# A decoder layer on eight cores: gate sums packed into two banks, head 0's softmax by bank, and two low parts moved

## The chip, the cores and the metric

The kernel runs on all 8 cores of one Trainium2 chip, two dies of four cores. Each core computes 128 of the 1024 tokens of one layer; there is no exchange between cores. The time is the device time in microseconds of the slowest core. Each core has five engines that run their own instruction streams and meet at semaphores: TensorE (PE, its weight loads shown as PEld), VectorE (DVE), ScalarE (ACT), GpSimd (POOL) and SyncE (SP), which issues nearly all DMAs.

## The reference, cut to what matters

```
h = rms_norm(x); z = h @ w_in              -> retention q, k, v, gate; latent c_q, c_kv; rotary key
o_r = retention(rope(q), rope(k), v)       -> group norm, silu gate
y_m = softmax over 1024 keys, 8 heads      -> latent attention (rank 128)
x1 = x + rms_norm([y_r, y_m] @ w_o)
f  = (gelu(conv3(h @ w_gate)) * conv3(h @ w_up)) @ w_down      D_FF = 2816 = 22 slices of 128
x2 = x1 + rms_norm(f)
e  = (p @ w_ple) * sigmoid(x2 @ w_ple_gate + b)                 1024 x 1024
out = x2 + rms_norm(e)
```

All inputs are f32. The attention for a core's 128 queries runs over all 1024 keys with a mask.

## The kernel before, in words

Everything is written out by hand: each engine has one Python function that emits its stream in order, and semaphores (`s.name`) tie the streams. The order of the work is the order of the code and of a few tables. Weights arrive as 98 units of 128x1024 in a ring of 15 slots; SyncE sends for a unit once its slot's last reader is done.

Large products are split in three passes of a faster format: a high part (ScalarE, `part_hi`, a rounded copy) and a low part (VectorE, `part_lo`, what rounding lost) of the weights, and the same of the activations. `PASSES` is (high, high), (high activation, low weight), (low, high).

**Attention.** For each head n, `score(n)` on TensorE fills two banks of 512 columns (2 and 3 for odd n, 0 and 1 for even n). VectorE's `top(n)` takes the negated maximum of 1024 columns, ScalarE's `softmax(n)` the exponential with its sum, VectorE's `invert(n)` the reciprocal, GpSimd multiplies. `score(n)` waits for `exp_done` of head n - 2, whose banks it takes. Ahead of head 0's maximum VectorE makes the padded queries `q_pad` (L1247, two products of 64 rows, one for each head of a pair). TensorE needs both (`q_ready`, 2) in `score_slots(0)` (L1651), the first key-query products of the retention, which stand between `score(1)` and `score(2)`.

**Feed-forward.** Slice j: gate and up products (L1573), VectorE's `norm_up` (L1375), ScalarE's `tap` (L1004), VectorE's `convolve` (L1388), ScalarE's `gelu` (L1011), VectorE's `multiply` (L1403 to L1406: the high half `f_hi`, then the low half `f_ready`), and three slices later the down product (L1865), six matmuls of 512 columns into banks 4 and 5. The table `PARTS_IN` says after which slice's steps a matrix row's high and low parts are made. Rows 0 to 21 are those of the down matrix, rows 22 to 29 those of the gate matrix.

**Tail.** After the last down product: ScalarE squares both halves of f with their sums (L1024), VectorE multiplies by the gain (L1429) and adds up the total (L1423), GpSimd takes the power (L739), VectorE adds `x2` in four quarters of columns (L1434), TensorE transposes each (L1894, `turn_x2`) into banks 0 and 1, ScalarE and VectorE split it into high and low (L1031, L1439). Then 96 gate products of 256 columns (L1898): for k = 0 to 5 all four quarters q of each pass, and for the last two k quarter by quarter, so that sigmoid (L1037), product (L1457) and squares (L1041) can follow a quarter. Gate sums of quarter q lie in bank 4 + q and begin with a bias product of one row (L1906). Banks 4 and 5 are those that f lies in, so biases 0 and 1 wait for `f_gained` and `f_sq`. Idle-work (`keep_warm`, L1579) is matmuls whose result nobody reads.

Of the kernel before, what the change touches and what calls it, by code (L numbers as in the profile page):

```python
# [19 lines left out]
P = 128  # L20
BANK = 512
# [8 lines left out]
ROPE_DIM = 32  # L30
# [9 lines left out]
F_WAIT = 4  # L40
# [68 lines left out]
PARTS_IN.update({16: (15, 16), 17: (17,), 18: (18, 19), 19: (20,), 20: (21,), 21: ()})  # L109
F_SLOTS = 6  # L110
# [123 lines left out]
def place(nc, ctx, io):  # L234
# [86 lines left out]
    m.bias = late("bias_rows", COLS)  # L321
# [39 lines left out]
    m.neg_top, m.total, m.inverse = (late(n, HEADS + 1) for n in ("neg_top", "total", "inverse"))  # L361

# [107 lines left out]
    s.score_done = sem("score_done")  # L470
    s.top_ready = sem("top_ready")
# [97 lines left out]

def halves(ap):  # L570

    return ap[:, 0:2 * OWN].rearrange("p (z n) -> p z n", z=2)
# [7 lines left out]
def sync_program(sp, m):  # L580
# [66 lines left out]
    for u in range(BASE_SLOTS, UNITS):  # L647
        if u == U_UV + RING:

            for g in range(KEPT_ROWS):  # L650
                sp.dma_start(m.row_gains[:, g, :], io.row_gains[g].partition_broadcast(P)).then_inc(s.row_gains_in, 16)
            for q in range(QUARTERS):
                sp.dma_start(m.bias[q * ROPE_DIM:q * ROPE_DIM + 1, :], io.bias[q:q + 1, :]).then_inc(s.row_gains_in, 16)
        unit(u)
# [6 lines left out]
def pool_program(pool, m):  # L661
# [79 lines left out]
    pool.wait_ge(s.row_gains_in, 16 * (KEPT_ROWS + QUARTERS))  # L741
# [8 lines left out]
def scalar_program(act, m):  # L750
# [262 lines left out]
    for j in range(FF_TILES):  # L1013
        for i in PARTS_IN.get(j, ())[0:1]:
            part_hi(i)
        tap(j)
        gelu(j)
        for i in PARTS_IN.get(j, ())[1:2]:
            part_hi(i)
    for i in range(FF_TILES, FF_TILES + 3):  # L1020
        part_hi(i)
# [3 lines left out]
    part_hi(FF_TILES + 3)  # L1025
    for i in range(QUARTERS):
        if i == 2:
            for n in range(FF_TILES + 4, FF_TILES + KD):
                part_hi(n)
        act.wait_ge(s.x2_turned, i + 1)  # L1030
        act.activation(quarter(m.x2_T[0], i), ps[:, i % 2, 0:COLS].rearrange("p (k n) -> p k n", k=2), ACT.Copy).then_inc(s.x2_hi, 1)  # L1031
    own(act.activation(m.lat_junk[:, 0:1], m.ones[:, 0:1], ACT.Sigmoid))

    def sigmoid(i):

        act.wait_ge(s.gate_done, i + 1)
        act.activation(column_block(m.sig, i), ps[:, 4 + i, 0:COLS], ACT.Sigmoid).then_inc(s.sig_done, 1)  # L1037
# [15 lines left out]
def vector_program(dve, m):  # L1053
# [191 lines left out]
    for z in range(2):  # L1245
        rows = slice(z * HEAD_DIM, (z + 1) * HEAD_DIM)
        dve.tensor_tensor(m.q_pad[rows, :, z, :], m.q_cos[rows], inner[rows], ALU.mult).then_inc(s.q_ready, 1)  # L1247

# [39 lines left out]
    def top(n):  # L1288
        rows = P if n < HEADS else HEADS * HALO
        bank = 2 * (n % 2)  # L1290
        dve.wait_ge(s.score_done, n + 1)
        dve.tensor_reduce(m.neg_top[0:rows, n:n + 1], ps[0:rows, bank:bank + 2, :].rearrange("p a n -> p (a n)"), AX, ALU.max,
                          negate=True).then_inc(s.top_ready, 1)

    def invert(n):
        rows = P if n < HEADS else HEADS * HALO
        dve.wait_ge(s.exp_done, n + 1)
        dve.reciprocal(m.inverse[0:rows, n:n + 1], m.total[0:rows, n:n + 1]).then_inc(s.inv_ready, 1)  # L1298
# [8 lines left out]
    early = {1: [lambda: mask_sT(0)], 2: [lambda: mask_sT(1)],  # L1307
# [100 lines left out]
    for j in range(FF_TILES):  # L1408
        norm_up(j)
        for i in PARTS_IN.get(j, ())[0:1]:  # L1410
            part_lo(i)
        convolve(j)
        multiply(j)
        for i in PARTS_IN.get(j, ())[1:2]:
            part_lo(i)
    part_lo(FF_TILES)
# [3 lines left out]
    dve.wait_ge(s.row_gains_in, 16 * (KEPT_ROWS + QUARTERS))  # L1420
# [24 lines left out]
    part_lo(FF_TILES + 2)  # L1445
    add_x2(3)
    x2_lo(1)
    part_lo(FF_TILES + 3)
    x2_lo(2)
    part_lo(FF_TILES + 4)  # L1450
    x2_lo(3)
    for i in range(FF_TILES + 5, FF_TILES + KD):
        part_lo(i)
# [19 lines left out]
def tensor_program(pe, m):  # L1473
# [102 lines left out]
    def keep_warm(count):  # L1576

        for _ in range(count):
            pe.matmul(ps[:, 7, 0:P], m.ones, m.ones, start=True, stop=True)  # L1579
# [126 lines left out]
    def score(n):  # L1706

        rows = P if n < HEADS else HEADS * HALO
        if n < HEADS:
            lat, rotary = [part[:, n, HALO:OWN] for part in m.q_lat], m.qp_rows[:, n, HALO:OWN]  # L1710
        else:
            lat, rotary = m.q_lat_halo, m.qp_halo
        if n >= 2:
            pe.wait_ge(s.exp_done, n - 1)
        if n == 1:
            pe.wait_ge(s.silu_done, 2)
        if n == HEADS:
            pe.wait_ge(s.halo_hi, 2)
            pe.wait_ge(s.halo_lo, 1)
        for c in range(SEQ // BANK):  # L1720
            out = ps[0:rows, 2 * (n % 2) + c, :]
            cols = slice(c * BANK, (c + 1) * BANK)
            pe.matmul(out, rotary, m.pe_T[:, cols], start=True, stop=False)  # L1723
            if n == HEADS:
                pe.matmul(out, m.identR[:, 0:rows], m.mask[:, SEQ_MASK + c * BANK:SEQ_MASK + (c + 1) * BANK], start=False, stop=False)
            elif (c + 1) * BANK == SEQ:
                pe.matmul(out[:, BANK - SEQ_MASK:BANK], m.identR, m.mask[:, 0:SEQ_MASK], start=False, stop=False)
            for a, b in PASSES:
                last = pe.matmul(out, lat[a], m.lat_T[b][:, cols], start=False, stop=(a == 1))  # L1729
        last.then_inc(s.score_done, 1)  # L1730
# [166 lines left out]
    def gate(k, q, a, b):  # L1897
        return pe.matmul(ps[:, 4 + q, 0:COLS], m.x2_T[a][:, k, :], column_block(m.parts[b][(FF_TILES + k) % PARTS], q),  # L1898
                         start=False, stop=(k == KD - 1 and a == 1))
# [4 lines left out]
    def add_bias(q):  # L1904
        row = slice(q * ROPE_DIM, q * ROPE_DIM + 1)
        pe.matmul(ps[:, 4 + q, 0:COLS], m.ones[row, :], m.bias[row, :], start=True, stop=False)  # L1906
# [21 lines left out]
    for q in range(QUARTERS):  # L1928
        for k in range(KD - GATE_TAIL, KD):
# [117 lines left out]
```

## Time and profile before

| | us |
|---|---|
| median of 2 runs | 355.92 (355.46 to 356.38) |
| the profiled execution | 355.62 |
| its span, slowest core (core 6) | 354.1 |
| spans of cores 0 to 7 | 352.4, 353.1, 353.4, 353.9, 353.2, 353.7, 354.1, 351.1 |
| TensorE busy | 341.7 (97%) |
| VectorE busy | 215.4 (61%) |
| ScalarE busy | 156.7 (44%) |
| GpSimd busy | 68.8 (19%) |
| chain that ended last | PE 81%, DVE 6%, issue 5%, DMA 3%, ACT 2% |

The profiled execution's time holds 1.5 us beyond the span of its slowest core. Times within the profile are counted from the span's start. A row of a timeline merges instructions of one kind: its length is from the first start to the last end. Neighbouring instructions overlap by some 0.1 us in such rows, because the next is issued while the last drains. The idle time in brackets stands ahead of the row's first instruction, with the work that ended it.

### The profile page before, as it was taken

Reading aid. Unit: us, or ns where it says so; the run is one execution under the profiler, and the core shown is the slowest. Engines: PE = TensorE matmul, PEld = TensorE weight load, DVE = VectorE, ACT = ScalarE, POOL = GpSimd, SP = SyncE. Lnnn points to the kernel's source line nnn. Section 1 sums busy time; section 2 is a strip of 40 time slices with the busy share of each in tenths; the row PEclk is TensorE's granted clock in tenths of the full one; section 3 lists DMA queues with packets and bytes.
Section 4 is the critical chain, followed back from the end, with each engine's and each line's share of the span. In section 5 each row is a group of like instructions: output and inputs, shape, how many; then the busy total and the mean of one; then the engine's idle time right before and its main releaser. Section 6 shows DMA issues by size and latency. Waiting matters only on the chain.

```text
span 354.1 us, 7414 instructions; the slowest of 8 cores (351.1 to 354.1 us)
## 1 busy us (share of the span) xinstructions
PE 341.7 (97%) x2422; PEld 311.8 (88%) x2422; DVE 215.4 (61%) x471; ACT 156.7 (44%) x326; POOL 68.8 (19%) x105
## 2 busy tenths in 40 slices
PE   6999999999999999999999999999999999999992
PEld 6899899999898999868879997999999999998692
DVE  0699894447313335874667036488876677876864
ACT  3556722433402234754564115555544344554643
POOL 2233675506324260031212000000000000000003
PEclk9899999999999999999999999999999999999698
DMA  5999699332000199980000079999999999993001
GB/s 159 288 315 315 184 319 323 136 118 100 23 0 0 33 280 325 330 299 2 0 4 2 0 241 314 335 284 317 313 326 310 320 316 319 314 327 132 2 1 59
DMA packets 20061, 68.92 MB, mean 195 GB/s; under 512 B 2228, under 2 KB 3640, under 8 KB 20024
## 3 DMA queue, kind: packets, MB, share of 16 engines
q1 hardware_dynamic: 19448, 67.58, 59.7%
q10 hardware_dynamic: 576, 0.87, 0.9%
q8 instruction: 20, 0.33, 0.4%
q14 instruction: 17, 0.14, 0.2%
HBM read 67.92 MB, written 0.52 MB: 193 GB/s over the span
## 4 chain that ended last, share of the span: by engine, by line
PE 81%; DVE 6%; issue 5%; DMA 3%; ACT 2%; SPq 1%; DVEq 0%; POOLq 0%; POOL 0%; ACTq 0%
PE banks L1573 27%; PE banks L1490 22%; PE banks L1865 7%; PE banks L1772 4%; PE banks L1898 3%; PE banks L1754 3%; DMA w_raw<-in_w_kvl 3%; PE banks L1729 3%; PE banks L1739 2%; PE banks L1547 1%; PE banks L1723 1%; PE banks L1843 1%; PE banks L1631 1%; DVE rope_cos L1097 1%; DVE part L1379 1%
## 5 line engine op out<-in xcount | busy, mean ns | idle before, releaser
L1573 PEld LDWEIGHTS banks<-h_own,unit_slot 128*128 128x128 f32 x864 | 100.8, 190 | 2.1 <-issue 0.4
L1573 PE MATMUL banks<-h_own,unit_slot 128*128 128x130 f32 x864 | 102.0, 275 | 0.1
L1490 PE MATMUL banks<-w_kvl,x_part 128*128 128x336 f32 (+1 forms) x504 | 94.1, 346 | 1.8 <-ACT w_kvl L757 1.6
L1490 PEld LDWEIGHTS banks<-w_kvl,x_part 128*128 128x128 f32 x504 | 84.2, 191 | 10.4 <-issue 2.7
L1004 ACT ACTIVATE conv_acc<-up_normed,gains 128x128 f32<-128x128 f32 x44 | 19.4, 487 | 27.7 <-DVE up_normed L1375 27.6
L1865 PE MATMUL banks<-part,ffn_inner 128*128 128x512 f32 x88 | 27.8, 405 | 0.0
L1388 DVE SCALAR_TENSOR_TENSOR conv_acc<-up_normed,gains,conv_acc 128x128 f32<-128x128 f32 x88 | 25.1, 346 | 2.2 <-ACT conv_acc L1004 2.1
L1119 DVE SCALAR_TENSOR_TENSOR rope_products<-banks,rstd_x,rope_cos 128x512 f32<-128x512 f32 x8 | 6.0, 750 | 31.8 <-PE banks L1490 31.3
L788 ACT ACTIVATE lat_raw<-banks,rstd_x 128x160 f32<-128x160 f32 x8 | 3.1, 392 | 47.2 <-PE banks L1490 47.2
L739 POOL TENSOR_TENSOR rstd_row<-total_row,neghalf 128x1 f32<-128x1 f32 x2 | 1.1, 554 | 113.5 <-DVE total_row L1423 113.5
L1060 DVE SCALAR_TENSOR_TENSOR w_kvl<-w_raw,w_kvl 128x592 fp32r<-128x592 f32 x16 | 14.6, 926 | 12.0 <-ACT w_kvl L757 12.0
L730 POOL TENSOR_SCALAR probs<-probs,inverse 128x1024 f32<-128x1024 f32 (+1 forms) x9 | 10.1, 1124 | 53.1 <-DVE inverse L1298 53.1
L995 ACT ACTIVATE part<-unit_slot 128x1024 fp32r<-128x1024 f32 x18 | 18.4, 1042 | 0.0
L1865 PEld LDWEIGHTS banks<-part,ffn_inner 128*128 128x128 f32 x88 | 15.9, 188 | 2.7
L1011 ACT ACTIVATE gelu<-conv_acc 128x128 f32<-128x128 f32 x22 | 6.8, 310 | 22.6 <-DVE conv_acc L1388 22.6
L1865 PE MATMUL banks<-part_rows,ffn_inner 128*128 128x512 f32 x44 | 16.1, 407 | 0.0
L1375 DVE TENSOR_TENSOR up_normed<-banks,norm_own 128x260 f32<-128x260 f32 x22 | 9.4, 426 | 10.8 <-PE banks L1573 10.6
L1304 DVE TENSOR_TENSOR probs_T<-banks,probs_T 128x512 fp32r<-128x512 f32 x16 | 10.3, 685 | 9.0 <-ACT probs_T L929 9.0
L1379 DVE TENSOR_TENSOR part<-unit_slot,part 128x1024 fp32r<-128x1024 f32 x13 | 15.7, 1217 | 0.0
L1772 PE MATMUL banks<-mix,unit_slot 128*128 128x130 f32 x128 | 15.3, 276 | 0.0
L1772 PEld LDWEIGHTS banks<-mix,unit_slot 128*128 128x128 f32 x128 | 14.7, 190 | 0.2 <-issue 0.2
L1379 DVE TENSOR_TENSOR part<-unit_slot,part_rows 128x1024 fp32r<-128x1024 f32 x12 | 14.6, 1216 | 0.0
(229 smaller groups left out, 558.4 us busy)
## 6 DMA issues: line engine op xcount, KB each, us to landing
unit_slot<-in_units SPq DMA_DIRECT2D x98, 512.0 KB, 7.7
w_raw<-in_w_kvl SPq DMA_DIRECT2D x7, 596.0 KB, 12.8
x_row<-in_x_rows SPq DMA_DIRECT2D x8, 512.0 KB, 8.2
x_raw<-in_x_turned SPq DMA_DIRECT2D x6, 512.0 KB, 6.1
row_gains<-in_row_gains SPq DMA_DIRECT2D x2, 512.0 KB
mask_raw<-in_masks SPq DMA_DIRECT2D x1, 640.0 KB, 6.4
consts<-in_consts SPq DMA_DIRECT2D x1, 582.0 KB, 11.4
x_own<-in_x_own SPq DMA_DIRECT2D x1, 520.0 KB, 10.6
```

Of the source, the lines that this page charges most:

```text
L995: act.activation(m.parts[0][i % PARTS], m.slots[u % RING], ACT.Copy).then_inc(s.part_hi, 1)
L1004: act.activation(m.acc[:, j % 2, i, :], m.up[:, j % 2, i, HALO:OWN], ACT.Identity, scale=m.gains[:, C_TAP2 + c:C_TAP2 + c + 1], bias=m.gai ...
L1060: dve.scalar_tensor_tensor(m.w[1][:, k, cols], m.w_raw[:, k, cols], m.w_in[:, k, 0:1], m.w[0][:, k, cols].bitcast(F32), ALU.mult, ALU.subt ...
L1379: dve.tensor_tensor(m.parts[1][i % PARTS], m.slots[MOVING[i] % RING], m.parts[0][i % PARTS].bitcast(F32), ALU.subtract).then_inc(s.part_lo, 1)
L1388: return dve.scalar_tensor_tensor(acc, z[:, i, HALO - back:OWN - back], m.gains[:, tap + c:tap + c + 1], acc, ALU.mult, ALU.add)
L1490: last = pe.matmul(out, m.x[xi][t][:, k, :], m.w[wi][:, k, a:b], start=(k == 0 and xi + wi == 0), stop=(k == KD - 1 and (xi, wi) == end))
L1573: last = pe.matmul(out, w[:, k, :], acts[:, k, :], start=(k == 0), stop=(k == KD - 1))
L1729: last = pe.matmul(out, lat[a], m.lat_T[b][:, cols], start=False, stop=(a == 1))
L1754: last = pe.matmul(ps[:, 6, 0:2 * P], m.lat_parts[a][:, t, :], m.prob_T[b][:, t, :, :], start=(t == 0 and a + b == 0), stop=(t == TILES - ...
L1772: return pe.matmul(ps[:, MIX_BANKS[b // 2], (b % 2) * OWN:(b % 2 + 1) * OWN], w[:, k * P:(k + 1) * P], m.mix[:, k, :], start=(k == 0 and b ...
L1865: last = pe.matmul(ps[:, 4 + c, :], m.f[a][:, j % F_SLOTS, :], column_half(m.parts[b][j % PARTS], c), start=(j == 0 and a + b == 0), stop= ...
L1898: return pe.matmul(ps[:, 4 + q, 0:COLS], m.x2_T[a][:, k, :], column_block(m.parts[b][(FF_TILES + k) % PARTS], q), start=False, stop=(k == ...
```

## The change

1. `gate_bank`: the gate sums of quarters 0 and 2 lie in the two halves of bank 6, of quarters 1 and 3 in those of bank 7. The bias comes as two rows of 512 columns, and both bias products stand right behind the last down product, ahead of the idle-work, of which there is half as much. In the last two k, quarters 2 and 3 wait for the sigmoids of quarters 0 and 1. Each k waits for the high part first and for the low part at its second pass.
2. `HIGH_IN` and `LOW_IN`: the high part of row 22 moves into slice 20, its low part into slice 21, between `norm_up` and `convolve`; high part 24 moves behind the squares of f, and parts 25 to 29 are spread otherwise between the copies of x2. The second low half of x2 is taken ahead of the fourth x2.
3. Head 0: maximum and exponential by bank, then a minimum of the two negated maxima and a sum of the two totals; `score(2)` waits by bank. The second product of padded queries stands behind head 0's maximum.

```diff
-F_WAIT = 4
+F_WAIT = 2
+HIGH_IN = dict(PARTS_IN)
+HIGH_IN[20] = (21, 22)
+LOW_IN = dict(PARTS_IN)
+LOW_IN[21] = (22,)
...
+def gate_bank(ps, q):
+    return ps[:, 6 + q % 2, (q // 2) * COLS:(q // 2 + 1) * COLS]
...
+        if n == 0:
+            for c in range(2):
+                act.activation(column_half(m.prob[:, 0, :], c), ps[:, c, :], ACT.Exp, bias=m.neg_top[:, 0:1],
+                               accum_out=m.half_total[:, c:c + 1]).then_inc(s.exp_done if c else s.exp_half, 1)
+            return
...
-    for i in range(FF_TILES, FF_TILES + 3):
-        part_hi(i)
+    part_hi(FF_TILES + 1)
...
-    part_hi(FF_TILES + 3)
+    part_hi(FF_TILES + 2)
     for i in range(QUARTERS):
         if i == 2:
-            for n in range(FF_TILES + 4, FF_TILES + KD):
-                part_hi(n)
+            part_hi(FF_TILES + 3)
+            part_hi(FF_TILES + 4)
+        if i == 3:
+            part_hi(FF_TILES + 5)
...
+        if n == 0:
+            dve.wait_ge(s.score_half, 1)
+            dve.tensor_reduce(m.half_top[:, 0:1], ps[:, 0, :], AX, ALU.max, negate=True).then_inc(s.top_half, 1)
+            dve.wait_ge(s.score_done, 1)
+            dve.tensor_reduce(m.half_top[:, 1:2], ps[:, 1, :], AX, ALU.max, negate=True).then_inc(s.top_half, 1)
+            dve.wait_ge(s.top_half, 2)
+            dve.tensor_tensor(m.neg_top[:, 0:1], m.half_top[:, 0:1], m.half_top[:, 1:2], ALU.min).then_inc(s.top_ready, 1)
+            return
...
-        if n >= 2:
+        if n > 2:
             pe.wait_ge(s.exp_done, n - 1)
...
+            if n == 2:
+                pe.wait_ge(s.exp_done if c else s.exp_half, 1)
...
-    keep_warm(F_WAIT)
-    pe.wait_ge(s.row_gains_in, 16 * (KEPT_ROWS + QUARTERS))
-    add_bias(2)
-    add_bias(3)
+    def add_bias(h):
+        row = slice(h * ROPE_DIM, h * ROPE_DIM + 1)
+        pe.matmul(ps[:, 6 + h, :], m.ones[row, :], m.bias[row, :], start=True, stop=False, skip_group_check=True)
+
+    pe.wait_ge(s.row_gains_in, 16 * (KEPT_ROWS + 2))
+    pe.wait_ge(s.up_normed, FF_TILES)
+    add_bias(0)
+    add_bias(1)
+    keep_warm(F_WAIT, bank=0)
     for q in range(2):
-        pe.wait_ge(s.f_gained, q + 1)
-        pe.wait_ge(s.f_sq, q + 1)
-        add_bias(q)
         turn_x2(q)
...
-        gate_parts(k)
+        pe.wait_ge(s.part_hi, FF_TILES + k + 1)
         for a, b in PASSES:
+            if b == 1:
+                gate_parts(k)
...
     for q in range(QUARTERS):
+        if q >= 2:
+            pe.wait_ge(s.sig_done, q - 1)
```

VectorE around head 0's maximum, before: `q_pad` are the padded queries, `neg_top` the maxima of heads 0 and 1, `s_T` the masked key-query products.

```order
L1242 TENSOR_TENSOR q_cos<-q_cos,q_sin 128x520
L1247 TENSOR_TENSOR q_pad<-q_cos,consts 64x4x130 x2
L1292 TENSOR_REDUCE neg_top<-banks 128x1 x2
L1298 RECIPROCAL inverse<-total 128x1
L1209 TENSOR_TENSOR s_T<-banks,consts 128x2x130 x2
```

The same place in the changed kernel.

```order
L1264 TENSOR_TENSOR q_cos<-q_cos,q_sin 128x520
L1270 TENSOR_TENSOR q_pad<-q_cos,consts 64x4x130
L1319 TENSOR_REDUCE half_top<-banks 128x1
L1321 TENSOR_REDUCE half_top<-banks 128x1
L1323 TENSOR_TENSOR neg_top<-half_top 128x1
L1270 TENSOR_TENSOR q_pad<-q_cos,consts 64x4x130
L1326 TENSOR_REDUCE neg_top<-banks 128x1
L1333 TENSOR_TENSOR total<-half_total 128x1
L1334 RECIPROCAL inverse<-total 128x1
L1231 TENSOR_TENSOR s_T<-banks,consts 128x2x130 x2
```

The second product of padded queries has moved behind head 0's maximum, which is now three instructions, and an addition stands ahead of the reciprocal.

VectorE from slice 21 to the first x2, before: `part` rows are low parts, `conv_acc` the convolution, `ffn_gained` f times its gain.

```order
L1375 TENSOR_TENSOR up_normed<-banks,norm_own 128x260
L1388 SCALAR_TENSOR_TENSOR conv_acc<-up_normed,gains,conv_acc 128x128 x4
L1403 TENSOR_TENSOR ffn_inner_109<-gelu,conv_acc 128x128
L1404 TENSOR_TENSOR ffn_inner<-gelu,conv_acc 128x128
L1406 TENSOR_TENSOR ffn_inner_110<-ffn_inner,ffn_inner_109 128x128
L1379 TENSOR_TENSOR part_122<-unit_slot,part_115 128x1024
L1379 TENSOR_TENSOR part_123<-unit_slot,part_116 128x1024
L1429 TENSOR_TENSOR ffn_gained<-banks,row_gains 128x512
L1423 TENSOR_SCALAR total_row<-sum_f 128x1
```

The same place in the changed kernel.

```order
L1411 TENSOR_TENSOR up_normed<-banks,norm_own 128x260
L1415 TENSOR_TENSOR part_124<-unit_slot,part_117 128x1024
L1424 SCALAR_TENSOR_TENSOR conv_acc<-up_normed,gains,conv_acc 128x128 x4
L1439 TENSOR_TENSOR ffn_inner_111<-gelu,conv_acc 128x128
L1440 TENSOR_TENSOR ffn_inner<-gelu,conv_acc 128x128
L1442 TENSOR_TENSOR ffn_inner_112<-ffn_inner,ffn_inner_111 128x128
L1415 TENSOR_TENSOR part_125<-unit_slot,part_118 128x1024
L1464 TENSOR_TENSOR ffn_gained<-banks,row_gains 128x512
L1458 TENSOR_SCALAR total_row<-sum_f 128x1
```

One low part of the two that stood behind the slice stands inside it, ahead of the convolution.

TensorE after the last down product, before: `bias_rows` are the bias products, `consts,x` the transposes of x2, `part,x_T` the gate products.

```order
L1579 MATMUL banks<-ones 128x128 x4
L1906 MATMUL banks<-bias_rows,ones 128x256 x3
L1894 MATMUL banks<-consts,x_128 128x128 x2
L1906 MATMUL banks<-bias_rows,ones 128x256
L1894 MATMUL banks<-consts,x_128 128x128 x2
```

The same place in the changed kernel.

```order
L1946 MATMUL banks<-bias_rows,ones 128x512 x2
L1615 MATMUL banks<-ones 128x128 x2
L1934 MATMUL banks<-consts,x_130 128x128 x4
L1938 MATMUL banks<-part_117,x_T_133 128x256 x4
L1938 MATMUL banks<-part_124,x_T_133 128x256 x4
```

Both biases stand ahead of the idle-work, and nothing is left between the two pairs of transposes. Each of these bias, idle-work and full-precision products is two records in a timeline.

## Rows read from the trace of the kernel before

**Rows 1.** The list of cores.

```profile
core 6: 354.1 us, clock 0.982
core 7: 351.1 us, clock 0.989
```

**Rows 2.** Timeline of core 6 around head 0: start, length, engine, instructions.

```profile
147.43 1.42 DVE L1247 TENSOR_TENSOR q_pad<-q_cos,consts 64x520 f32<-64x520 f32 x2 [0.53 <-DVE q_cos L1242]
147.43 0.85 PE L1729 MATMUL banks<-lat_T,q_lat 128*128 128x512 f32 x3
...
148.88 1.23 DVE L1292 TENSOR_REDUCE neg_top<-banks 128x1 f32<-128x1024 f32 x1
...
150.17 0.72 PE L1651 MATMUL banks<-q_pad,k_T 64*128 64x130 f32 x8
150.20 1.11 ACT L918 ACTIVATE probs<-banks,neg_top 128x1024 f32<-128x1024 f32 x1 [1.90 <-DVE neg_top L1292]
...
151.55 0.47 PE L1723 MATMUL banks<-pe_T,qp_rows 128*128 128x512 f32 x1 [0.66 <-ACT probs L918]
```

**Rows 3.** Timeline of core 6, VectorE, slice 21 to the first x2.

```profile
323.73 1.26 DVE L1388 SCALAR_TENSOR_TENSOR conv_acc<-up_normed,gains,conv_acc 128x128 f32<-128x128 f32 x4 [0.75 <-ACT conv_acc L1004]
...
326.10 0.29 DVE L1406 TENSOR_TENSOR ffn_inner<-ffn_inner,ffn_inner 128x128 fp32r<-128x128 f32 x1 [0.17 <-DVE ffn_inner L1404]
326.30 2.36 DVE L1379 TENSOR_TENSOR part<-unit_slot,part 128x1024 fp32r<-128x1024 f32 x2
328.71 0.69 DVE L1429 TENSOR_TENSOR ffn_gained<-banks,row_gains 128x512 f32<-128x512 f32 x1
329.32 0.20 DVE L1423 TENSOR_SCALAR total_row<-sum_f 128x1 f32<-128x1 f32 x1
...
330.40 1.28 DVE L1434 SCALAR_TENSOR_TENSOR x<-ffn_gained,rstd_row,x_rows 128x256 f32<-128x256 f32 x3 [0.28 <-POOL rstd_row L739]
```

**Rows 4.** Timeline of core 6, ScalarE, behind slice 21.

```profile
325.10 2.94 ACT L995 ACTIVATE part<-unit_slot 128x1024 fp32r<-128x1024 f32 x3
327.94 0.58 ACT L1024 ACTIVATE ple_sigmoid<-banks 128x512 f32<-128x512 f32 x1
328.42 0.19 ACT L1024 ACTIVATION_READ_ACCUMULATOR ple_sigmoid<-banks 128x1 f32 x1
```

**Rows 5.** Timeline of core 6, TensorE, last down product to the first gates.

```profile
326.46 0.39 PE L1865 MATMUL banks<-part,ffn_inner 128*128 128x512 f32 x1
...
327.85 1.05 PE L1579 MATMUL banks<-ones 128*128 128x128 f32 x8
328.83 1.49 PE L1906 MATMUL banks<-bias_rows,ones 1*128 1x256 f32 x6
331.03 0.66 PE L1894 MATMUL banks<-consts,x 128*128 128x128 f32 x2 [0.71 <-DVE x L1434]
...
333.11 5.17 PE L1898 MATMUL banks<-part,x_T 128*128 128x256 f32 x24
```

**Rows 6.** Granted clock (third value) by stretch: two of core 6, then two of core 4.

```profile
330.00:331.00 1.00, 0.33 (x2) 0.97 0.06 16
337.00:338.00 1.00, 1.00 (x8) 0.62 0.00 0
...
332.00:333.00 1.00, 1.00 (x6) 0.75 0.06 16
335.00:336.00 1.00, 1.00 (x7) 0.55 0.00 0
```

**Rows 7.** Two sigmoids of core 6, then T and the last sigmoid of core 7.

```profile
346.09 0.38 ACT L1037 ACTIVATE ple_sigmoid<-banks 128x256 f32<-128x256 f32 x1 [0.33 <-PE banks L1898]
...
347.51 0.38 ACT L1037 ACTIVATE ple_sigmoid<-banks 128x256 f32<-128x256 f32 x1
...
330.33 0.41 PE L1894 MATMUL banks<-consts,x 128*128 128x128 f32 x2 [0.70 <-DVE x L1434]
344.64 0.38 ACT L1037 ACTIVATE ple_sigmoid<-banks 128x256 f32<-128x256 f32 x1
```

More of the change, by code:

```diff
@@ L320, in place @@
     at_start()
-    m.bias = late("bias_rows", COLS)
+    m.bias = late("bias_rows", BANK)
     both = taken[0]
@@ L361, in place @@
     m.neg_top, m.total, m.inverse = (late(n, HEADS + 1) for n in ("neg_top", "total", "inverse"))
+    m.half_top, m.half_total = late("half_top", 2), late("half_total", 2)
     at_start(both)
@@ L470, in place @@
     s.score_done = sem("score_done")
+    s.score_half = sem("score_half")
+    s.top_half = sem("top_half")
+    s.exp_half = sem("exp_half")
     s.top_ready = sem("top_ready")
@@ L651, in sync_program @@
                 sp.dma_start(m.row_gains[:, g, :], io.row_gains[g].partition_broadcast(P)).then_inc(s.row_gains_in, 16)
-            for q in range(QUARTERS):
-                sp.dma_start(m.bias[q * ROPE_DIM:q * ROPE_DIM + 1, :], io.bias[q:q + 1, :]).then_inc(s.row_gains_in, 16)
+            for h in range(2):
+                sp.dma_start(m.bias[h * ROPE_DIM:h * ROPE_DIM + 1, :], io.bias[h:h + 1, :]).then_inc(s.row_gains_in, 16)
         unit(u)
@@ L1013, in scalar_program @@
     for j in range(FF_TILES):
-        for i in PARTS_IN.get(j, ())[0:1]:
+        for i in HIGH_IN.get(j, ())[0:1]:
             part_hi(i)
@@ L1017, in scalar_program @@
         gelu(j)
-        for i in PARTS_IN.get(j, ())[1:2]:
+        for i in HIGH_IN.get(j, ())[1:2]:
             part_hi(i)
-    for i in range(FF_TILES, FF_TILES + 3):
-        part_hi(i)
+    part_hi(FF_TILES + 1)
     for c in range(2):
@@ L1297, in invert @@
         dve.wait_ge(s.exp_done, n + 1)
+        if n == 0:
+            own(dve.tensor_tensor(m.total[:, 0:1], m.half_total[:, 0:1], m.half_total[:, 1:2], ALU.add))
         dve.reciprocal(m.inverse[0:rows, n:n + 1], m.total[0:rows, n:n + 1]).then_inc(s.inv_ready, 1)
@@ L1409, in vector_program @@
         norm_up(j)
-        for i in PARTS_IN.get(j, ())[0:1]:
+        for i in LOW_IN.get(j, ())[0:1]:
             part_lo(i)
@@ L1450, in vector_program @@
     part_lo(FF_TILES + 4)
+    part_lo(FF_TILES + 5)
     x2_lo(3)
-    for i in range(FF_TILES + 5, FF_TILES + KD):
+    for i in range(FF_TILES + 6, FF_TILES + KD):
         part_lo(i)
@@ L1574, in project, with keep_warm @@
         last.then_inc(s.unit_done, 1)
-    def keep_warm(count):
+    def keep_warm(count, bank=7):
         for _ in range(count):
-            pe.matmul(ps[:, 7, 0:P], m.ones, m.ones, start=True, stop=True)
+            pe.matmul(ps[:, bank, 0:P], m.ones, m.ones, start=True, stop=True)
     pe.wait_ge(s.filled, 1)
@@ L1729, in score @@
                 last = pe.matmul(out, lat[a], m.lat_T[b][:, cols], start=False, stop=(a == 1))
+            if n == 0 and c == 0:
+                last.then_inc(s.score_half, 1)
         last.then_inc(s.score_done, 1)
@@ L1897, in gate @@
     def gate(k, q, a, b):
-        return pe.matmul(ps[:, 4 + q, 0:COLS], m.x2_T[a][:, k, :], column_block(m.parts[b][(FF_TILES + k) % PARTS], q),
-                         start=False, stop=(k == KD - 1 and a == 1))
+        return pe.matmul(gate_bank(ps, q), m.x2_T[a][:, k, :], column_block(m.parts[b][(FF_TILES + k) % PARTS], q),
+                         start=False, stop=(k == KD - 1 and a == 1), skip_group_check=True)
     def gate_parts(k):
         pe.wait_ge(s.part_lo, FF_TILES + k + 1)
-    def add_bias(q):
-        row = slice(q * ROPE_DIM, q * ROPE_DIM + 1)
-        pe.matmul(ps[:, 4 + q, 0:COLS], m.ones[row, :], m.bias[row, :], start=True, stop=False)
-    keep_warm(F_WAIT)
-    pe.wait_ge(s.row_gains_in, 16 * (KEPT_ROWS + QUARTERS))
-    add_bias(2)
-    add_bias(3)
+    def add_bias(h):
[6 more added lines that the diff above has]
+    keep_warm(F_WAIT, bank=0)
     for q in range(2):
-        pe.wait_ge(s.f_gained, q + 1)
-        pe.wait_ge(s.f_sq, q + 1)
-        add_bias(q)
         turn_x2(q)
@@ L2028 @@
     shared["row_gains"] = np.stack([a[n][0] for n in ("g_post_ffn", "g_post_ple")])
-    shared["bias"] = a["b_ple_gate"][0].reshape(QUARTERS, COLS)
+    shared["bias"] = a["b_ple_gate"][0].reshape(2, 2, COLS).transpose(1, 0, 2).reshape(2, BANK)
     cores = [core_inputs(a, core, shared) for core in range(CORES)]
```

18 lines of the change are left out of this document (10 added, 8 removed).

## The prediction, written before the changed kernel ran

> **What bounds the kernel.** Read first the list of cores, then the chain, then the timeline of the three stretches that the diff touches, each with its engines side by side, and last the granted clock. The time is that of the slowest core: core 6 spans 354.1 us, core 7 only 351.1 [rows 1]. TensorE carries the chain, and it waits for another engine in only two places that the change reaches. The first is head 0. TensorE has finished the scores of heads 0 and 1 and the first key-query products (L1651, until 150.89), and stands 0.66 us until ScalarE's exponential of head 0 frees the banks; it starts head 2 at 151.55 [rows 2]. That exponential started at 150.20, after a maximum over 1024 columns of 1.23 us, which itself started at 148.88, behind two products of padded queries (L1247, 1.42 us), although the scores lay ready at 148.28 [rows 2]. The second place is the end of the feed-forward part: after the last down product TensorE fills time with idle-work and three bias products, and stands 0.71 us until VectorE's first x2 (L1434) at 330.40 lets it transpose at 331.03 [rows 3, 5]. Call that moment T.
>
> What follows T hangs on TensorE's clock. On core 6 it falls from 2.4 to 1.2 GHz at about 330.94 (mean 0.97 in 330 to 331) and comes back at about 337.76 (0.62 in 337 to 338): 6.8 us. On core 4 it is low for 3.4 us, from 332.5 (0.75) to 335.9 (0.55) [rows 6]; on core 7 never. These stand for the others: cores 1, 3 and 5 read like core 6, core 2 like core 4, core 0 like core 7. From T to the last sigmoid core 6 takes 347.51 - 331.03 = 16.48 us, core 7 344.64 - 330.33 = 14.31 [rows 4, 5, 7]. So the low clock is worth 2.2 us on the core that sets the time. Engines' busy shares tell nothing of this: TensorE reads busy all through the low stretch.
>
> **Head 0.** One product of padded queries now stands ahead of the maximum, one behind. Two take 1.42, so one takes 0.71 [rows 2]. The maximum of bank 0 starts at 148.18. A reduction of 512 columns has no row; bounds are the 128x512 product out of a bank (0.69, and 0.61 from its start to the next instruction's [rows 3]) and half of 1.23; I take the product, since the width is the same. Bank 1: 148.79 to 149.48 (its scores end 148.28). The minimum of the two waits for that write (0.17, the idle between two dependent VectorE instructions [rows 3]) and costs about the 0.20 of the equally tiny L1423: 149.85, against 150.11 before. ScalarE then does two exponentials of 512 columns, 0.48 each plus 0.19 to read the sum (the squares L1024, 0.58 long with the read 0.48 behind their start, are that size [rows 4]): bank 0 is free at 150.61, bank 1 at 151.18, against 151.40 (151.31, when the exponential ends, and 0.09 more for the read of its sum). The second padded product ends near 150.5, so the key-query products, which need both and take 0.72 less an overlap of 0.07 with what follows, slide from 150.17 to 150.65 (0.15 to wake, as from 151.40 to 151.55 [rows 2]) and make room at 151.30. Head 2 needs only bank 0 then, and starts at 151.30 instead of 151.55. **Gain 0.25 us**, bounds 0 (the products come as late as the exponential did) and 0.66 (the whole wait). What is queued behind the second padded product on VectorE is the maximum of head 1, whose scores are done by then: it starts near 150.5, and the extra addition ahead of head 0's reciprocal (0.2 and its wait) comes after it; both are hidden, because TensorE spends 2.1 us on the scores of head 2 before it asks for either. It shows no further wait until T, so the gain travels.
>
> **Last slice.** The low part of matrix row 22 moves in front of slice 21's convolution, which on VectorE today starts after 0.75 us of idle (wait for ScalarE's tap) [rows 3]. Two low parts back to back take 2.36, so one occupies 1.14. It starts 0.08 ahead of the end of the normalisation, as two of 1.22 in 2.36 do, so the convolution slides by 1.14 - 0.75 - 0.08, about 0.3 (bounds 0.25 and 0.5). The low half of the inner row, done at 326.39, is done at 326.7; the last down product starts at 326.46 and needs it for its third matmul, at 326.93 [rows 3, 5]. Cost 0, with 0.2 in hand. The high part 22 on ScalarE stands behind slice 20's gelu, where ScalarE has only slice 21's tap to wait for, and its matrix row was sent for three slices earlier: 0.
>
> Behind the slice VectorE now owes one low part, not two: free at 327.7, not 328.7. ScalarE owes one high part of the three that take 2.94 [rows 4], so it squares the first half as soon as it is summed (327.4; sum out at 328.07), and the second when the down product ends (328.02 to 328.12; sum out at 328.79). The total (L1423) moves from 329.32 to 328.90. From there to the first x2 nothing changes (1.08), so T comes **0.42 us earlier**. Bounds: 0.3 (square of the second half late) and 1.0 (a whole low part; excluded, since the second sum lands at 328.8).
>
> **Bias.** All four bias products are now two of 512 columns, in banks 6 and 7, right behind the last down product; the fourth (L1906, at the low clock) no longer stands between the two pairs of transposes. On core 6 the first gate product started at T + 2.08 (333.11 [rows 5]). Now: two pairs of transposes at the low clock, 0.66 each, end at T + 1.32; the copy that the gate needs is done by then. So the gates start at T + 1.4. But this is time at the low clock, worth half. The 96 gate products take 0.213 each there (256 columns at 1.2 GHz) and 0.118 at the high one (six per 0.71, the spacing of the sigmoids [rows 7]). If the clock is back at T + 6.8, 25 are done by then instead of 21, and the remaining 71 instead of 75 save 0.47; of it I keep **0.40**, as cores whose clock falls a little later paid less for that bias. Bounds: 0.2 and 0.7.
>
> **Last quarter.** Quarters 2 and 3 share banks 6 and 7 with quarters 0 and 1 and wait for their sigmoids. A sigmoid takes 0.38 and starts 0.10 after its quarter; a quarter takes 0.71 [rows 7]. The next-but-one quarter would like to start 0.54 after its predecessor's last result; 0.10 + 0.38 + about 0.15 to wake = 0.63, and the weights can't be fetched ahead, about 0.08. **Cost 0.17**, bounds 0 and 0.35.
>
> The Trainium skill's page "PSUM — Partial Sum Buffer" (section on bank collisions) says that TensorE may not write a bank that ScalarE reads, by whatever address. With four banks that rule asked for nothing here; with two it makes these two waits, and the sum without it would be 0.17 lower.
>
> Sum: 0.25 + 0.42 + 0.40 - 0.17 = **0.90 us**. The profiled execution took 355.62 (span 354.1 and 1.5 around it); it becomes 354.72. The median of the two timed runs, 355.92, is 0.30 above it, so the forecast is **355.0**.
>
> **Rivals.**
> (a) *The low stretch becomes short everywhere.* On cores 2 and 4 it lasted 3.4 us, and there the gates ran through nearly all of it. They start earlier now, so more cores may return after 3.4. If the slowest core has 3.4 at the latest place (T + 1.5 to T + 4.9), 16 gates are done at the low clock, and the end lies 1.27 instead of 0.40 nearer to T: 355.62 - (0.25 + 0.42 + 1.27 - 0.17) + 0.30 = 354.15, or 353.4 with an earlier place. Against: it takes all eight.
> (b) *The clock holds on all cores.* Then the tail is core 7's 14.31 less about 0.7 for the fourth bias and 0.5 for low parts that come sooner: T + 13.1, 3.4 nearer to T than core 6's 16.48, so 355.62 - 0.67 - 3.4 + 0.3 = 351.9. Against it: before, TensorE stood 0.71 us ahead of T and six of eight cores fell. Now its filler is shorter: from 327.85, two bias products (4 records of 512 columns, 0.23 each as in the down product, where six take 327.85 - 326.46) and half of the 1.05 us of idle-work end at 329.3, and it stands until T at 330.61, 1.3 us. The Trainium skill's "TensorE: Matmul & The Clock Gate" (section Why this matters for your kernels) holds that only long gaps between bursts bring half clock; by that rule this rival is the forecast, but the rows contradict it.
> (c) *Nothing gained.* Padded queries as late as the exponential (0), the total bound by the second square, fall a little later on the slowest core: 355.6 to 356.1. The change then doesn't do what it says.
> (d) *Slower.* The longer stand (1.3 for 0.71 us) and the thin bias work ahead of it keep the clock low half as long again as the longest stretch seen, 10.2 us, on the slowest core: the clock back at T + 10.7, 43 gates at the low rate, end 1.4 later than today relative to T. 355.62 + 1.4 - 0.67 + 0.17 + 0.3 = 356.8. It decides once the stretch passes about 8.5 us. Against: on all six cores it ended once the gates had run without a break.
>
> **Numbers.** Forecast 0.60, (a) 0.17, (b) 0.04, (c) 0.12, (d) 0.07. Range 353.3 to 356.1: it takes in (a), (c) and the bounds of the terms, and leaves out (b) and (d). A change of under 2% (7.1 us) can't be told from none by the verdict: faster by more 0.01, within 0.98, slower 0.01, for no case reaches 7 us.
>
> **What would show it.** Head 2's first score follows the first key-query products without a wait for ScalarE's exponential (if it waits, (c)), and those products start 0.4 us after head 1's scores end. The total of the squares comes 1.05 us after TensorE's last down product is issued, not 1.47. The wait before the first x2 transposes reads 1.2 to 1.3 us. Gates start at T + 1.3 to 1.4 at the low clock. Clock: 6.8 us low on at least one of the slowest cores; 3.4 at most says (a), 10 says (d). Waits of 0.1 to 0.2 us for a sigmoid in the last quarters. A wait of TensorE inside the last down product would make the slice's cost wrong.

## The result and the profile after

The changed kernel took **353.77 us** (median of 11 runs, 353.13 to 354.9) against 355.91 for the kernel before in the same comparison: ratio 0.9943, 95% interval 0.9927 to 0.9958, so 1.5 to 2.6 us less. The forecast was 355.0 in a range of 353.3 to 356.1. The time lies inside the range, but the gain is twice the 0.9 us that the sum gave. In some executions some of the cores show a much lower granted clock and take about 20 us longer (374 to 376 us for the kernel before); the ratios are of executions without that, and a core without it is called undisturbed.

The profiled execution took 354.29 us. The list of cores (compare [rows 1]) and the busy line:

```profile
core 0: 352.7 us, clock 0.981
core 1: 350.1 us, clock 0.984
core 7: 348.7 us, clock 0.995
```

```profile
PE 338.7 (96%) x2414; PEld 309.5 (88%) x2414; DVE 215.4 (61%) x474; ACT 157.1 (45%) x328; POOL 67.9 (19%) x105
```

VectorE's work is the same to 0.1 us. TensorE is busy 3 us less, 341.7 before: part of its work ran at the higher clock, and two idle-work matmuls are gone.

**Head 0.** The timeline of core 0, the slowest now (compare [rows 2]; this core reaches head 0 1.05 us later than core 6 did before):

```profile
148.47 0.69 DVE L1270 TENSOR_TENSOR q_pad<-q_cos,consts 64x520 f32<-64x520 f32 x1 [0.53 <-DVE q_cos L1264]
149.09 0.67 DVE L1319 TENSOR_REDUCE half_top<-banks 128x1 f32<-128x512 f32 x1
149.69 0.67 DVE L1321 TENSOR_REDUCE half_top<-banks 128x1 f32<-128x512 f32 x1
150.46 0.16 DVE L1323 TENSOR_TENSOR neg_top<-half_top 128x1 f32<-128x1 f32 x1
150.66 0.70 DVE L1270 TENSOR_TENSOR q_pad<-q_cos,consts 64x520 f32<-64x520 f32 x1
...
150.72 0.69 ACT L934 ACTIVATE probs<-banks,neg_top 128x512 f32<-128x512 f32 x1 [1.37 <-DVE neg_top L1323]
151.50 0.72 PE L1687 MATMUL banks<-q_pad,k_T 64*128 64x130 f32 x8 [0.21 <-DVE q_pad L1270]
152.15 0.50 PE L1761 MATMUL banks<-pe_T,qp_rows 128*128 128x512 f32 x1
```

TensorE's wait has changed its source and its size: 0.66 us for ScalarE's exponential became 0.21 for the second padded product, and head 2 (152.15) follows without another. From the last L1723 row of head 1 to the first of head 2 (L1761 now) it was 2.50 to 2.52 us on all eight cores and is 2.06 to 2.08: **0.45 us gained**.

**The end of the feed-forward part.** The timeline of the same core (compare [rows 3 to 5]):

```profile
327.14 1.22 DVE L1415 TENSOR_TENSOR part<-unit_slot,part 128x1024 fp32r<-128x1024 f32 x1
328.86 0.69 DVE L1464 TENSOR_TENSOR ffn_gained<-banks,row_gains 128x512 f32<-128x512 f32 x1 [0.50 <-ACT ple_sigmoid L1042]
329.56 0.21 DVE L1458 TENSOR_SCALAR total_row<-sum_f 128x1 f32<-128x1 f32 x1
...
330.65 1.28 DVE L1469 SCALAR_TENSOR_TENSOR x<-ffn_gained,rstd_row,x_rows 128x256 f32<-128x256 f32 x3 [0.27 <-POOL rstd_row L753]
```

```profile
328.28 0.40 PE L1905 MATMUL banks<-part,ffn_inner 128*128 128x512 f32 x1
328.61 1.13 PE L1946 MATMUL banks<-bias_rows,ones 1*128 1x512 f32 x4
329.66 0.71 PE L1615 MATMUL banks<-ones 128*128 128x128 f32 x4
331.28 0.81 PE L1934 MATMUL banks<-consts,x 128*128 128x128 f32 x4 [0.91 <-DVE x L1469]
332.32 4.61 PE L1938 MATMUL banks<-part,x_T 128*128 128x256 f32 x24 [0.23 <-ACT x_T L1051]
```

VectorE is free at 328.36 and now itself waits 0.50 us, for ScalarE's squares. From the start of the last down record to T it was 3.41 us and is 3.00: **0.41 us gained**. TensorE stands 0.91 us ahead of T.

**The clock behind T.** Granted clock (third value) of core 0, then of core 4 (compare [rows 6]):

```profile
332.00:333.00 1.00, 0.77 (x5) 0.83 0.00 0
333.00:334.00 1.00, 1.00 (x7) 0.50 0.06 16
...
336.00:337.00 1.00, 1.00 (x11) 0.97 0.00 0
```

```profile
330.00:331.00 1.00, 0.94 (x4) 0.56 0.00 0
...
333.00:334.00 1.00, 1.00 (x8) 0.73 0.00 0
```

Both are at 1.2 GHz for 3.4 us, core 4 from T on, core 0 from T + 1.4 on. So are cores 2, 3 and 5. Cores 1, 6 and 7 never are. No core shows 6.8 us, where four did before (cores 1, 3, 5 and 6). From T to the start of the last sigmoid core 0 takes 14.87 us, against core 6's 16.48 before. What follows the last sigmoid is 6.5 to 6.8 us in both kernels. But the tail alone doesn't decide which core is slowest: T lies between 328.56 and 331.28 us on the eight cores, further apart than their tails (13.33 to 14.87), and core 0 has both the latest T and the longest tail.

The sigmoids of core 0 (compare [rows 7]):

```profile
343.86 0.39 ACT L1059 ACTIVATE ple_sigmoid<-banks 128x256 f32<-128x256 f32 x1 [1.19 <-PE banks L1938]
344.57 0.38 ACT L1059 ACTIVATE ple_sigmoid<-banks 128x256 f32<-128x256 f32 x1 [0.32 <-PE banks L1938]
...
345.44 0.38 ACT L1059 ACTIVATE ple_sigmoid<-banks 128x256 f32<-128x256 f32 x1
```

0.71 us apart, then 0.87: quarter 2 waited for a sigmoid, and that costs 0.16.

### The profile page after: what moved, and what is told of

Same layout as the page of the kernel before. It is cut to its first block, busy times and chain, and to the rows that moved or that the text cites. A ratio compares the mean times of both kernels' runs of the same rounds, so it can differ in the third digit from the quotient of the medians.

```text
span 352.7 us, 7410 instructions; the slowest of 8 cores (348.7 to 352.7 us)
## 1 busy us (share of the span) xinstructions
PE 338.7 (96%) x2414; PEld 309.5 (88%) x2414; DVE 215.4 (61%) x474; ACT 157.1 (45%) x328; POOL 67.9 (19%) x105
## 4 chain that ended last, share of the span: by engine, by line
PE 90%; DVE 3%; DMA 2%; issue 2%; ACT 1%; DVEq 0%; POOLq 0%; POOL 0%; SPq 0%; ACTq 0%
PE banks L1526 30%; PE banks L1609 27%; PE banks L1905 8%; PE banks L1812 4%; PE banks L1794 3%; PE banks L1938 3%; PE banks L1767 3%; DMA x_second<-in_x_turned 2%; PE banks L1779 2%; PE banks L1583 1%; PE banks L1761 1%; PE banks L1883 1%; PE banks L1687 1%; PE banks L1667 1%; PE banks L1708 1%
## 5 line engine op out<-in xcount | busy, mean ns | idle before, releaser
L1415 DVE TENSOR_TENSOR part<-unit_slot,part_rows 128x1024 fp32r<-128x1024 f32 x12 | 14.5, 1216 | 0.1
```

The lines of the kernel that those rows point to most:

```text
L1415: dve.tensor_tensor(m.parts[1][i % PARTS], m.slots[MOVING[i] % RING], m.parts[0][i % PARTS].bitcast(F32), ALU.subtract).then_inc(s.part_lo, 1)
```

## The experiments

The first four ran on another chip, on which all cores' granted clock is lower in the dense part (mean 0.91 to 0.94); the kernel before takes 375.17 us there, so only ratios and pieces of the trace are compared with the other experiments, which ran on two chips at full clock.

**One part at a time** (each is the kernel before with the hunks of one part of the diff, and nothing of the other two).

```diff
+# e1_gate: gate_bank, two bias products, F_WAIT = 2, sigmoid waits
+# e2_parts: HIGH_IN, LOW_IN, high parts 24 to 29 spread, fourth x2 later
+# e3_head: maximum and exponential of head 0 by bank, q_pad around
```

> Only the gate sums in two banks and both biases at once; head 0 and the low parts as before. Theory A (the fourth bias stood between the two pairs of transposes and kept the gates back; with it gone the gates start 1.0 to 1.3 us after T and the low-clock stretch lasts at most 3.4 us on every core): from T to the last sigmoid 14.8 to 15.1 us on cores whose clock falls, none near 16.5; median 1.2 to 1.7 us under before. Rival B (the stretch is short by chance of the moment it began, or by the shift of T): some of the eight cores still read 6.8 us low and 16.4 us from T; median within 0.6 us of before.

> Only the high and low parts of the gate matrix in other places; biases, banks and head 0 as before. T comes 0.4 us nearer to the last down product (3.0 us instead of 3.4 from the start of its last record). Theory A: the low-clock stretches stay as before, 6.8 us on about half of the cores, 16.4 to 16.5 us from T to the last sigmoid there; median 0.3 to 0.6 us under before. Rival B (the earlier T and the earlier parts shorten the stretch): no core with 6.8 us; median 1.5 us or more under before.

> Only head 0's maximum and exponential by bank and the padded queries around them. From the start of head 0's scores to the start of head 2's 5.05 us instead of 5.50, and everything behind it 0.45 us earlier; the tail as before. Both theories: median 0.3 to 0.6 us under before. If the gain does not travel to the end: 0.

Banks and biases alone: ratio 0.9985 (0.9968 to 1.0003). Parts alone: 0.9959 (0.9939 to 0.9979). Head 0 alone: 0.9978 (0.9954 to 1.0003), 0.8 us of 375; on its cores 0 to 3 the piece from head 1 to head 2 takes 2.03 to 2.07 us against 2.48 to 2.53 with the old order (e1, e2), on cores 4 to 7 1.83 to 1.84 against 2.01 to 2.20, so on that chip half of the cores gain only 0.2. The three add to 2.9 us, with 0.7 to 0.9 of uncertainty on each, against 2.0 together, which is no contradiction. **Only the moved parts are told from nothing**, by 1.5 us, though their own path to T promised 0.42. The interval of the 1.5 goes from 0.8 to 2.3. Neither of the two theories for e2_parts came whole: one core was low for 6.8 us (16.46 us from T to the last sigmoid) and four for 3.4, where theory A had half the cores at 6.8 and rival B none. What else the parts brought shows on the core of the kernel before that never ran at the low clock, core 7, in the gate products on TensorE:

```profile
338.19 0.71 PE L1898 MATMUL banks<-part_rows,x_T 128*128 128x256 f32 x4 [0.32 <-DVE part L1379]
...
341.82 0.71 PE L1898 MATMUL banks<-part,x_T 128*128 128x256 f32 x4 [0.20 <-DVE part L1379]
```

TensorE stands twice for VectorE's low parts. Counted from start to start against the undisturbed rate, 0.118 us a product, the two cost 0.48 and 0.36 us. With the parts moved, the cores without a low clock have no such wait: 13.33 us from T to the last sigmoid in e2_parts, 13.34 in the changed kernel, 14.30 before. Core 6 had no such wait before, because its slow products gave VectorE the time.

With banks and biases alone the stand ahead of T is longest, and on core 5 the clock fell ahead of T. Its timeline, then its granted clock:

```profile
344.61 0.71 PE L1584 MATMUL banks<-ones 128*128 128x128 f32 x4
346.63 1.09 PE L1899 MATMUL banks<-consts,x 128*128 128x128 f32 x4 [1.30 <-DVE x L1439]
```

```profile
346.00:347.00 1.00, 0.37 (x2) 0.57 0.00 0
...
352.00:353.00 1.00, 1.00 (x7) 0.52 0.00 0
```

It was low for 6.8 us from T - 0.5 on, and took 16.02 us to the last sigmoid. So the long stretch, which theory A excluded, is possible with the new tail too.

**e4_fill6: the changed kernel without the stand ahead of T.**

```diff
-F_WAIT = 2
+F_WAIT = 6
```

> The changed kernel with six matmuls of idle-work ahead of T instead of two: 8 more records at 0.11 us, which end about where T lies, so that the stand of 0.91 us ahead of T goes to about 0. Theory A goes on: the clock falls because TensorE stands and does thin work ahead of T; filled, it falls on few cores or none, and those read 13.3 us from T to the last sigmoid; the time falls by up to 1.5 us against the changed kernel, if no core is left low, and by nothing if one is. Rival C (the one-row bias products and the transposes alone bring the fall): four or five of eight cores low as before, no gain; and 0.1 us lost where the filler runs past T.

Ratio 0.992 (0.9889 to 0.9952). TensorE on core 0:

```profile
347.38 1.60 PE L1615 MATMUL banks<-ones 128*128 128x128 f32 x12
348.99 0.81 PE L1934 MATMUL banks<-consts,x 128*128 128x128 f32 x4
350.03 3.09 PE L1938 MATMUL banks<-part,x_T 128*128 128x256 f32 x24 [0.23 <-ACT x_T L1051]
```

The wait is gone, and with it every low stretch behind T: all eight cores take 13.33 to 13.35 us to the last sigmoid. The first 24 gate products take 3.09 us instead of the 4.61 of core 0 in the changed kernel. The interval of the ratio overlaps that of the changed kernel (0.9927 to 0.9958), so the times alone don't show a gain over it.

**e5_after: the changed kernel again**, on a chip at full clock, as the measure for the next three (no edit).

> The changed kernel once more, for the same chip as its neighbours here and for eight more cores. Theory A (a low stretch that begins within about 0.7 us of T used to last 6.8 us, because the gates came 1.7 to 2.1 us after T; now they come after 1.04 and such a stretch ends after 3.4): cores with a stretch that begins 0 to 0.7 us after T read 3.4 us and 14.9 from T to the last sigmoid, those without 13.3. Rival B (chance alone): one to four of eight read 6.8 us and about 16.

353.44 us, ratio 0.9939 (0.992 to 0.9958). Five of eight cores were low, all for 3.4 us, three of them from T + 0.1 to T + 0.3 on, as theory A had it.

**e6_nogate: the changed kernel with the old banks and biases.**

```diff
-    return ps[:, 6 + q % 2, (q // 2) * COLS:(q // 2 + 1) * COLS]
+    return ps[:, 4 + q, 0:COLS]      # and the four bias products where they stood
```

> Head 0 and the low parts changed, biases and gate banks as before. Theory A: without a fall 13.3 us from T to the last sigmoid and with 3.4 us low 14.85, both as in the changed kernel, so that the new banks bring nothing to such cores; a stretch that begins less than 0.7 us behind T lasts 6.8 us and gives 16.5, and only there the two kernels differ. Median 0.3 to 1.0 us above the changed kernel of this call. Rival B: no difference of the medians beyond 0.3 us.

With the four bias products also come back the four idle-work matmuls and the wait for both parts ahead of each k. 353.72 us, ratio 0.9943 (0.9923 to 0.9963): the same as with the new banks, as rival B had it. Gates start at T + 1.16 instead of 1.04, no sigmoid is waited for (0.16), and the cores without a low clock take 13.32 to 13.34 us again. The new banks and biases brought nothing that can be measured here: what the missing fourth product gives, the sigmoid wait takes back.

**e7_best and e8_before_fill: idle-work in other places.** The first is the changed kernel with six idle-work matmuls ahead of T and 20 at the very start; the second is the kernel before with three more ahead of T.

```diff
-F_WAIT = 2          # e7_best
+F_WAIT = 6
-WARM_UP = 12
+WARM_UP = 20
...
+        if q == 0:           # e8_before_fill, behind the third bias
...
+            for _ in range(3):
+                pe.matmul(ps[:, 0, 0:P], m.ones, m.ones, start=True, stop=True)
```

> The changed kernel with six matmuls of idle-work ahead of T, and 20 instead of 12 at the start of the kernel, where TensorE stands 0.6 to 4.2 us until the first weights are split. Tail as in e4_fill6: 13.3 us on every core. If the stand at the start costs clock too (theory A carried there), no core is low between its first product and 20 us, and the time is up to 1.7 us under the same tail with 12. If not, the start gains nothing, and cores whose weights come before 8.6 us lose up to 1 us; the slowest core decides.

> The kernel before with three matmuls of idle-work between the third bias and T, which fill its stand of 0.70 us; nothing else. If the stand is what brings the fall, whatever the order of biases: no or few cores low, 14.3 us from T to the last sigmoid, and the median 0.8 to 2 us under before. If the thin one-row products bring it: four or more cores low as before, no gain.

e7_best: **352.64 us**, ratio 0.9922 (0.9899 to 0.9946), no core low behind T (13.32 to 13.36 us). e8_before_fill: 354.56 us, ratio 0.9971 (0.9954 to 0.9987): three cores still low, each 3.4 us from T + 1.0 to T + 1.3 on, five not, at 14.30 to 14.33. So idle-work ahead of T is worth 1.0 us to the kernel before, without any of the change, but in that kernel it doesn't keep the clock up on all cores.

**e9_spacer and e10_before_again: what makes a stretch long?** The second is the kernel before, for eight more cores.

```diff
+        if q == 1:
+            pe.matmul(ps[:, 4, 0:COLS], m.ones[0:1, :], m.bias[0:1, 0:COLS], start=True, stop=True)
         turn_x2(q)
```

> The changed kernel with one more one-row product of 256 columns (into bank 4, read by nobody) between the first and the second pair of x2 transposes, where the kernel before had its fourth bias. So far every low-clock stretch that began up to 0.6 us after T lasted 6.8 us where a one-row product stood behind T (the kernel before, four cores; the low and high parts alone, one core) and 3.4 us where none did (the changed kernel, four cores). If that product is what makes the stretch long, at least one core that falls up to 0.6 us after T shows 6.8 us again and the slowest core takes 16.0 to 16.4 us from T to the last sigmoid: time about 1.5 us above the changed kernel, ratio near 0.998. If the product only costs its own time, early stretches stay at 3.4 us, the tail of a low core is 14.6 to 15.1 us, ratio 0.994 to 0.995. If no core falls early the run does not tell.

> The kernel before, once more, for eight more cores. If long stretches belong to this kernel's tail, those that begin up to 0.6 us after T last 6.8 us again (16.5 us from T to the last sigmoid) and those from 0.8 us on 3.4 us (15.0). If the length is drawn anew in each execution, an early one of 3.4 us or a late one of 6.8 us should turn up.

e9_spacer: ratio 0.9971 (0.995 to 0.9993), 1.0 to 1.1 us above what the changed kernel gave in two comparisons (their intervals overlap this one), though the product costs 0.12 in its trace (gates at T + 1.16, 13.48 us on the cores without a low clock). But its two low cores fell at T + 0.8 and T + 1.5 and were low 3.4 us, so the profile doesn't tell. e10_before_again, whose three executions all took 374 to 375 us, is read for its tail alone, on its six undisturbed cores: low from T + 0.1 and T + 0.2 for 6.8 us on cores 5 and 7, from T + 0.7 to T + 1.5 for 3.4 us on three, never on one. Granted clock of its core 5:

```profile
330.00:331.00 1.00, 1.00 (x3) 0.52 0.00 0
...
336.00:337.00 1.00, 1.00 (x7) 0.56 0.00 0
```

All traces together: with the four old bias products (the kernel before twice, e2, e3, e6, e8) all seven stretches that began up to T + 0.6 lasted 6.8 us, and all 21 later ones 3.4. With the two new ones (the changed kernel twice, e1, e4, e7, e11, e12) one of six early ones was long, the one that began ahead of T, and none of thirteen later ones.

**e11_fill6 and e12_warm20: the two halves of e7_best apart**, with the edits shown there, one in each.

> The changed kernel with six idle-work matmuls between the biases and the transposes instead of two, so that TensorE does not stand ahead of T. No core should read a low clock in the tail: T to the last sigmoid 13.3 us on all eight, against 14.9 on the slowest of the changed kernel. If the slowest core is one of those that fall, 1.5 us come off: 352.0 to 352.5, ratio 0.990. If the tail's slowest core isn't the one that sets the time (the start of the kernel does), less than 0.8 us: ratio 0.992 to 0.993.

> The changed kernel with 20 idle-work matmuls at the very start instead of 12, the tail as in the changed kernel. If the low clock between 8 and 15 us of the span costs time on the slowest core, the start of head 0 moves ahead on all cores and 0.5 us or more come off (353.0, ratio below 0.993). If TensorE waits for loads in that stretch, the clock there costs nothing: 353.5, ratio 0.994, and the cores low in the tail stay at 14.9 us.

e11_fill6: ratio 0.9932 (0.9916 to 0.9948). All eight cores take 13.32 to 13.35 us from T, as expected, but the time came down by only some 0.3 us from the changed kernel's ratios, not 1.5. Over its four undisturbed executions the slowest core's span is 351.2 us on average against 352.0 to 352.3 for the changed kernel, but the time around the span is 2.2 us instead of 1.5. Why that grew stays open. In its profile the slowest core is again the one with the latest T (331.25 us), so with the tails equal T alone decides. e12_warm20: ratio 0.9918 (0.9902 to 0.9934). Its three low cores took 14.72 to 14.86 us, as in the changed kernel, so whatever it gains lies at the start; its interval overlaps that of the changed kernel. Granted clock of core 0 there at the start, then of core 0 of the changed kernel:

```profile
10.00:12.00 2.00, 2.00 (x13) 1.00 1.01 337
12.00:14.00 2.00, 1.31 (x8) 1.00 1.01 308
```

```profile
10.00:12.00 2.00, 1.81 (x5) 0.50 1.07 351
12.00:14.00 2.00, 2.00 (x8) 0.50 0.94 284
```

With 20 idle-work matmuls no core of two profiles is low there; with 12, 72 of 96 are, for 3.4 or 6.8 us. Two profiles are few, though: in that of e11_fill6, with 12, only two of eight cores are low. In the ten profiles of chips at full clock the last L1723 or L1761 row of head 1 starts at 148.3 us on average on the 33 cores never low at the start, at 148.5 on the 30 low for 3.4 us, and at 149.5 on the 17 low for 6.8 us: cores with that long stretch come 1.2 us later to the first heads. That the stretch is what delays them is argued from these averages; no run changed it alone. The intervals of e7, e11 and e12 overlap each other and those of the changed kernel; all three beat the kernel before, and e7_best has the lowest median. So the traces show the low stretches gone, but the times don't show a gain over the changed kernel.

## Why the prediction was inside its range and its sum too small

- **What bounds the kernel**: right. TensorE carries the end (PE 90% of the chain), and the low clock behind T separates the cores.
- **Head 0, 0.25 forecast, 0.45 measured**: right in mechanism, the second padded product being the last to arrive, but mis-sized. The half maximum starts 0.62 behind the padded product's start (taken: 0.75), the next 0.60 later, the minimum waits 0.10 (0.17), and the second padded product starts 0.20 behind it. The key-query products start 0.21 us after head 1's scores end, not 0.4.
- **Last slice, 0.42 forecast, 0.41 measured**: right. The total is added up 1.28 us behind the start of TensorE's last down record, 1.70 before: 0.42, as worked out. The low part inside the slice cost nothing, and no wait stands inside the last down product.
- **Last quarter, 0.17 forecast, 0.16 measured**: right. The Trainium skill's "PSUM — Partial Sum Buffer" (section on bank collisions), by which TensorE must not write a bank while ScalarE reads it, is why the wait is in the code; no run shows the two without it. The 0.08 taken for the weights had no row: their load starts at 344.47, 0.22 behind the end of quarter 0's sigmoid, and the product at 344.58, 0.11 later.
- **Bias, 0.40 less 0.17 forecast: this step failed.** It let the slowest core keep a low stretch of 6.8 us. Neither profile of the changed kernel has one. Averaged over cores, and with the moved parts in it, T to the last sigmoid was 15.51 us in the two profiles of the kernel before (14 undisturbed cores: three of 14.3, five of 15.0, six of 16.5) and is 14.21 in the two of the changed kernel (six of 13.3, four of 14.5, six of 14.9): 1.30, not 0.23. With 0.45 and 0.41 this is 2.16 us, against 2.0 measured. That agreement is rough, as the time goes by one core and not by the average: between the two slowest cores profiled the tail shrank by 1.61 and the spans by 1.4, because core 0 came 1.05 later to head 0. So rival (a), which had 0.17 and gave 354.15 or 353.4, is what happened. But the 1.30 is the whole tail's and not the bias term's: e6_nogate has the old biases and banks and the same ratio, 0.9943, so the 0.40 less 0.17 that the sum gave them is nothing that can be measured. Within this term, the gates' start (T + 1.3 to 1.4 at the low clock) was near: 1.25 on core 4.
- **What the sum overlooked**: TensorE's waits for low parts in the gate products, since they were read on core 6 alone, whose low clock hid them. On the cores never low this is nearly the whole 0.96 between 14.30 and 13.34, and e2_parts has it without the new banks. On cores low for 3.4 us only 0.2 of it shows (15.04 to 14.87). So the 0.42 for the moved parts was right for the way to T and left out what they save behind it. By time alone they are worth 1.5 us in e2_parts.
- **The stand ahead of T**: forecast 1.3 us, measured 0.91. Four bias records took 1.13 where 0.92 was taken, and idle-work 0.71 where 0.52 was.
- **Rival (b)**, the clock holding on all cores (351.9), did not happen with a stand of 0.91 us. Its tail of 13.1 us is near the 13.34 of cores never low, but by luck: it took 0.7 for the fourth bias, whose absence moves the gates by 0.12 (T + 1.16 to T + 1.04), and 0.5 for low parts that come sooner, which are worth 0.98 in e2_parts (14.31 to 13.33). The Trainium skill's "TensorE: Matmul & The Clock Gate" (section Why this matters for your kernels) names long gaps between bursts as what brings half clock; here five of eight cores fell with that stand, and none once e4, e7 and e11 had filled it. **Rival (d)**, slower by a longer low stretch: no run shows 10.2 us, though of e1's two longest stands one (1.30) came with a fall ahead of T, the other (1.31) with one at T + 2.0. **Rival (c)**, nothing gained, fell with both traces.

**What stays open.** That the long stretch went is seen, not explained. The banks and biases look like its cause by the count of stretches (seven of seven early ones long, then one of six), but e6_nogate, with the old biases, was as fast as the whole change and had three late falls and no early one. Whether fewer early falls or shorter ones made the rest of the gain would need many more traced cores than these.

## What to carry to other kernels

Read the waits of a tail on a core of each clock level: one at the low clock hides waits that bind the others, and the slowest core before need not be the pattern of the slowest after. Where TensorE stands under a microsecond ahead of a dense stretch, try products that nobody reads until the awaited operand is there, and look at the granted clock on all cores: here that took the low clock away from every core of three profiles, and gained 1.0 us on the kernel before. Price a chain of short VectorE instructions by the distance of their starts, not by their lengths.

## What the runs showed of the hardware

- A stand of 0.6 to 1.3 us ahead of T, with one-row products and transposes around it, went with a clock of 1.2 GHz on two to six of eight cores in each of ten profiles; the low stretch was 3.4 us or 6.8, and nothing between. With the stand filled, no core of 24 fell in the changed kernel (e4, e7, e11), and three of eight in the kernel before (e8).
- A low stretch of 3.4 us cost 1.2 us where it began within 0.3 us of T, before the gates (13.34 to 14.54), and 1.5 where it lay wholly in them (14.86).
- The same program took 355.9 us on one chip and 375.2 on another whose cores all showed a lower granted clock in the dense part.
- The time around the slowest core's span is no constant: 1.5 us on average in the changed kernel, 1.6 in e4 and e12, 2.2 in e7 and e11.
